# Reordering the weight stream of a two-layer trunk and loading the next attention's first group within it

**Profiler page.** One profiled execution on the slowest core, in us unless ns is written; L12 is line 12 of the kernel. 1 busy time (PEld: TensorE's weight loads), 2 busy tenths in 40 slices (PEclk: granted clock), 3 DMA queues, 4 the chain that ended last, 5 costly groups with the idle time before them and its releaser, 6 DMA issues. The chain is left out here.

```text
span 1563.3 us, 25211 instructions; the slowest of 8 cores (1549.3 to 1563.3 us)
## 1 busy us (share of the span) xinstructions
PE 1364.6 (87%) x9952; PEld 1229.1 (79%) x9952; DVE 794.6 (51%) x1523; ACT 630.4 (40%) x1160; POOL 281.1 (18%) x318
## 2 busy tenths in 40 slices
PE   3799999987897488879789999999998886887997
PEld 1699988876665265579789999999998885667997
DVE  1576643124454855766864545465335743653431
ACT  1565432125555642254553343344443532433320
POOL 0121110013100204122320111012333131410000
PEclk9799999998998699989899999999999998998999
DMA  9797632369856557674342232244456547616994
GB/s 267 245 284 232 211 114 91 114 201 283 263 172 191 169 178 231 185 221 144 123 132 90 78 92 78 89 125 137 147 155 135 149 138 200 170 27 181 293 304 141
DMA packets 113350, 264.91 MB, mean 169 GB/s; under 512 B 11408, under 2 KB 60784, under 8 KB 113104
## 3 DMA queue, kind: packets, MB, share of 16 engines
q1 hardware_dynamic: 85536, 212.59, 45.8%
q10 hardware_dynamic: 22096, 33.53, 7.4%
q0 software_dynamic: 5600, 17.17, 3.3%
HBM read 240.50 MB, written 22.74 MB: 168 GB/s over the span
## 5 line engine op out<-in xcount | busy, mean ns | idle before, releaser
L2954 PE MATMUL body_ps<-body_region,body_w_hi 128*128 128x388 f32 (+1 forms) x2496 | 530.9, 315 | 26.0 <-DVE body_w_lo L3068 17.1
L2954 PEld LDWEIGHTS body_ps<-body_region,body_w_hi 128*128 128x128 f32 x2496 | 411.5, 192 | 29.4 <-issue 13.7
L2954 PE MATMUL body_ps<-body_region,body_w_lo 128*128 128x388 f32 (+1 forms) x1248 | 355.1, 314 | 0.0
L1577 PE MATMUL proj_ps<-proj_area,proj_w_hi 128*128 128x512 f32 (+2 forms) x1040 | 254.3, 344 | 3.6 <-POOL proj_area L1742 3.4
L2954 PEld LDWEIGHTS body_ps<-body_region,body_w_lo 128*128 128x128 f32 x1248 | 224.0, 192 | 0.0
L3068 DVE TENSOR_TENSOR body_w_lo<-body_raw,body_w_hi 128x1024 fp32r<-128x1024 f32 (+1 forms) x132 | 159.8, 1212 | 89.5 <-ACT body_w_hi L2976 89.5
L1577 PEld LDWEIGHTS proj_ps<-proj_area,proj_w_hi 128*128 128x128 f32 x1040 | 182.9, 191 | 23.2 <-issue 3.7
L2976 ACT ACTIVATE body_w_hi<-body_raw 128x1024 fp32r<-128x1024 f32 (+1 forms) x132 | 135.6, 1029 | 85.7 <-PE body_ps L2954 40.9
L1577 PE MATMUL proj_ps<-proj_area,proj_w_lo 128*128 128x512 f32 (+2 forms) x520 | 167.6, 342 | 0.0
L3178 DVE SCALAR_TENSOR_TENSOR body_wide<-body_ps,pcol,body_wide 128x255 f32<-128x255 f32 (+1 forms) x176 | 89.3, 547 | 134.0 <-ACT body_wide L3048 132.8
L3048 ACT ACTIVATE body_wide<-body_ps,pcol 128x388 f32<-128x388 f32 (+1 forms) x88 | 51.4, 616 | 149.9 <-PE body_ps L2954 149.9
(11 more groups left out here) (343 smaller groups left out, 1930.1 us busy)
## 6 DMA issues: line engine op xcount, KB each, us to landing
body_raw<-in_w_up SPq DMA_DIRECT2D x60, 512.0 KB, 4.0
ring<-in_w_up SPq DMA_DIRECT2D x44, 512.0 KB, 5.4
gla_w_mod<-in_w_mod ACTq DMA_DIRECT2D x14, 1536.0 KB, 10.0
proj_w_raw<-in_w_a SPq DMA_DIRECT2D x41, 512.0 KB, 5.0
body_raw<-in_w_dn SPq DMA_DIRECT2D x32, 512.0 KB, 4.1
ring<-in_w_dn SPq DMA_DIRECT2D x16, 704.0 KB, 6.3
na_w_mod<-in_w_mod ACTq DMA_DIRECT2D x7, 1536.0 KB, 11.0
na_bias<-in_na_bias SPq DMA_DIRECT2D x8, 1280.0 KB, 12.3
```

The costliest lines, as they stand in the source:

```text
L1577: m = pe.matmul(ps[t % 3][:, at:at + n], wt[t % CUT_W][:, K * P:(K + 1) * P], h, start=(K == 0 and i == 0), stop=(K == KD - 1 and i == 2))
L2954: m = pe.matmul(at(j, s), wt[n % CUTS][:, w], h[s][:, K, :], start=(opens(t, K) and i == 0), stop=(shuts(t, K) and i == 2))
```

**Old kernel.**

| what | value |
|---|---|
| time, median of 3 | 1560.67 us (1558.41 to 1565.43) |
| profiled execution | 1565.09 us, span 1563.3 us (slowest core, core 1) |
| spans of the cores | 1549.3 to 1563.3 us |
| granted TensorE clock, mean | 0.938 to 0.944 |
| PE busy | 1364.6 us (87%) |
| DVE / ACT / POOL busy | 794.6 (51%) / 630.4 (40%) / 281.1 (18%) us |
| L2954, stream matmuls, high / low weights | 530.9 us x2496 / 355.1 us x1248 |
| L3068, DVE, low weights | 159.8 us x132 |
| L2976, ACT, high weights | 135.6 us x132 |

**Computes.**

```python
for i in range(DEPTH):
    hl = modulate(rmsnorm(xl, g_mix_pre[i]), m_l[0], m_l[1])
    hc = modulate(rmsnorm(xc, g_mix_pre[i]), m_c[0], m_c[1])
    if i % 2 == 0:   # layer 0: neighbourhood attention and gated linear attention
        yc, yl = mixer_na_gla(...)
    else:            # layer 1: sliding-window attention, rotary positions, sink logits
        yc, yl = mixer_swa(...)
    xl = xl + m_l[2] * rmsnorm(yl @ w_out[i], g_mix_post[i])
    hl = modulate(rmsnorm(xl, g_ffn_pre[i]), m_l[3], m_l[4])
    xl = xl + m_l[5] * rmsnorm(conv_ffn(hl, w_up[i], conv_w[i], conv_b[i], w_down[i]), g_ffn_post[i])
    if need_ctx:     # layer 0 only
        (the same for xc)

def conv_ffn(h, w_up, conv_w, conv_b, w_down):
    u = h @ w_up
    (convolution of width 3 over tokens, plus conv_b)
    gate, val = jnp.split(u, 2, axis=-1)
    return (jax.nn.silu(gate) * val) @ w_down
```

**Change tried.** LEAD goes from 8 to 10. The two near chains get later offsets for their means, squares and norms. A near down block is read in four runs (6, 6, 5, 5 tiles) instead of three (8, 6, 8). The projection into layer 1 is put into another order: before `in, query, query` four times and then the four context blocks; after, four near blocks, four queries, four context blocks, four queries. During the last four queries SyncE loads the first group of the sliding attention into tiles placed ahead, behind waits on the stores it reads from; the last four query blocks' stores are waited for only by the third group's load.

```diff
-LEAD = 8
+LEAD = 10
...
-    for b in range(KV_BLOCKS):
-        jobs += [("in", b, (0,))] + [("query", KV_BLOCKS + QUERIES * b + n, (0,)) for n in range(QUERIES)]
-    jobs += [("in", b, (1,)) for b in range(KV_BLOCKS)]
+    EARLY = QUERIES * KV_BLOCKS - 4
+    queries = [("query", KV_BLOCKS + n, (0,)) for n in range(QUERIES * KV_BLOCKS)]
+    jobs += [("in", b, (0,)) for b in range(KV_BLOCKS)] + queries[:EARLY] + [("in", b, (1,)) for b in range(KV_BLOCKS)] + queries[EARLY:]
...
-    starts = lambda j: [*range(LEAD, FT, KC), *range(0, LEAD, KC)] if jobs[j][0] == "down" and 0 in jobs[j][2] else \
-        list(range(0, depth[jobs[j][0]], KC))
-    steps = [(j, a, min(a + KC, depth[jobs[j][0]])) for j in range(J) for a in starts(j)]
+    NEAR_RUNS = [(LEAD, (LEAD + FT) // 2), ((LEAD + FT) // 2, FT), (0, LEAD // 2), (LEAD // 2, LEAD)]
+    runs = lambda j: NEAR_RUNS if jobs[j][0] == "down" and 0 in jobs[j][2] else \
+        [(a, min(a + KC, depth[jobs[j][0]])) for a in range(0, depth[jobs[j][0]], KC)]
+    steps = [(j, a, z) for j in range(J) for a, z in runs(j)]
...
-    chains = [(1, first_of("out", 0), 4, 0), (0, first_of("up", 1), 6, 0), (0, first_of("down", 1), 6, 1), (1, first_of("in", 0), 4, 1)]
-    scale_at = [([2] * 4 + [3] * 4, [2] * KD)[s] for s, _, _, _ in chains]
-    square_at = [([4, 4, 4, 5, 5, 5, 6, 6], [3] * 4 + [4] * 4)[s] for s, _, _, _ in chains]
-    norm_at = [([8, 8, 9, 9, 10, 10, 11, 11], [6] * 4 + [7] * 4)[s] for s, _, _, _ in chains]
+    chains = [(1, first_of("out", 0), 4, 0), (0, first_of("up", 1), 8, 0), (0, first_of("down", 1), 8, 1), (1, first_of("in", 0), 4, 1)]
+    mean_at = [(1, 0)[s] for s, _, _, _ in chains]
+    scale_at = [([3] * 4 + [4] * 4, [2] * KD)[s] for s, _, _, _ in chains]
+    square_at = [([5, 5, 5, 6, 6, 6, 7, 7], [3] * 4 + [4] * 4)[s] for s, _, _, _ in chains]
+    norm_at = [([10, 10, 11, 11, 12, 12, 13, 13], [6] * 4 + [7] * 4)[s] for s, _, _, _ in chains]
...
-                        if t == t0:
+                        if t == t0 + mean_at[c]:
                             means(c, 0)
-                        if t == t0 + 1:
+                        if t == t0 + mean_at[c] + 1:
                             broadcast(c, 0)
...
+def swa_queries(net, queue, g, q, q_sw, done):
+
+    rows, base = GROUP * HEAD, 2 * KV * HEAD
+    qr = net.proj1_d[base + g * rows:base + (g + 1) * rows, EDGE_AT:EDGE_AT + EDGED]
+    queue.dma_start(q[:], qr.rearrange("(c p) t -> p c t", c=2)).then_inc(done, 16)
+    swap = qr.rearrange("(c h two) t -> two h c t", c=2, two=2)
+    for odd in range(2):
+        queue.dma_start(q_sw[odd::2], swap[1 - odd]).then_inc(done, 16)
...
+def swa_keys(net, queue, g, h, k, k_sw, done):
+
+    kr = net.proj1_d[g * HEAD:(g + 1) * HEAD, :]
+    kswap = kr.rearrange("(h two) t -> two h t", two=2)
+    at = h * (P // 2)
+    queue.dma_start(k[at:at + P // 2, :], kr).then_inc(done, 16)
+    for odd in range(2):
+        queue.dma_start(k_sw[at + odd:at + P // 2:2, :], kswap[1 - odd]).then_inc(done, 16)
...
+def swa_values(net, queue, g, vt, done):
+
+    queue.dma_start(vt[:], net.proj1_d[(KV + g) * HEAD:(KV + g + 1) * HEAD, :]).then_inc(done, 16)
...
-                sp.wait_ge(x2_stored, 16)
-                sp.wait_ge(mm, first_of("in", 1) + 1)
-                for dst, src in ((net.rope_q, net.rope_q_d), (net.rope_k, net.rope_k_d), (net.swa_mask, net.swa_mask_d)):
-                    sp.dma_start(dst[:], src.rearrange("n p t -> p n t")).then_inc(net.swa_const_in, 16)
-                sp.dma_start(net.swa_sinks[:], net.swa_sink[0:1, :].to_broadcast([P, SWA_HEADS])).then_inc(net.swa_const_in, 16)
+                    if t == first_of("in", 1) + 4:
+                        sp.wait_ge(x2_stored, 16)
+                        sp.wait_ge(mm, first_of("in", 1) + 1)
+                        for dst, src in ((net.rope_q, net.rope_q_d), (net.rope_k, net.rope_k_d), (net.swa_mask, net.swa_mask_d)):
+                            sp.dma_start(dst[:], src.rearrange("n p t -> p n t")).then_inc(net.swa_const_in, 16)
+                        sp.dma_start(net.swa_sinks[:], net.swa_sink[0:1, :].to_broadcast([P, SWA_HEADS])).then_inc(net.swa_const_in, 16)
+                sp.wait_ge(stored[0], base[0] + 16 * 3)
+                sp.wait_ge(stored[1], base[1] + 16 * 2)
+                sp.wait_ge(stored[2], base[2] + 16 * 3)
+                swa_queries(net, sp, 0, net.swa_q, net.swa_q_sw, net.swa_in)
+                for h in range(2):
+                    swa_keys(net, sp, 0, h, net.swa_k, net.swa_k_sw, net.swa_in)
+                swa_values(net, sp, 0, net.swa_vt, net.swa_in)
                 for n in range(LAST, len(plains)):
-                    store(sp, n).then_inc(last_stored, 16)
-                sp.wait_ge(last_stored, 16 * 4)
+                    store(sp, n).then_inc(net.late_queries, 16)
...
                     if banded:
+                        if g == 2:
+                            sp.wait_ge(net.late_queries, 16 * 4)
                         load_queries(sp, g)
...
                 if banded:
-                    load_queries(sp, 0)
-                    load_keys(sp, 0, 0)
                     load(1)
...
-                else:
-                    load_keys(act, 0, 1)
-                    load_values(act, 0)
                 values(0)
```

More of the change, by code:

```diff
@@ L840, in attention_stage @@
             rope_q, rope_k, mask, sink_all = net.rope_q, net.rope_k, net.swa_mask, net.swa_sinks
-        q, k = two("q", [P, CHUNKS, QT]), two("k", [P, KT])
-        vt = two("vt", [VC, KT])
+        if banded:
+            q, k, vt = ([first, sb(f"{name}_{n}1", shape)] for first, n, shape in (
+                (net.swa_q, "q", [P, CHUNKS, QT]), (net.swa_k, "k", [P, KT]), (net.swa_vt, "vt", [VC, KT])))
+        else:
+            q, k, vt = two("q", [P, CHUNKS, QT]), two("k", [P, KT]), two("vt", [VC, KT])
         runs = [slice(2, 2 + BAND), slice(NEAR, T0), slice(1, 3 + BAND, BAND + 1)] if banded else [slice(0, TOK)]
@@ L853, in attention_stage @@
         if banded:
-            q_sw, k_sw = two("q_sw", [P, CHUNKS, QT]), two("k_sw", [P, KT])
+            q_sw, k_sw = [net.swa_q_sw, sb(f"{name}_q_sw1", [P, CHUNKS, QT])], [net.swa_k_sw, sb(f"{name}_k_sw1", [P, KT])]
             sink8 = sb(f"{name}_sink8", [P, SWA_HEADS + KV])
@@ L870, in attention_stage @@
         ps_y = pb(f"{name}_ps_y", [P, 512])
-        ld = [sem(f"ld{r}") for r in range(2)]
+        ld = [net.swa_in if banded else sem("ld0"), sem("ld1")]
         bias_in = [sem(f"bias_in{r}") for r in range(2)]
@@ L953, in load_queries @@
         def load_queries(queue, g):
[L954 to L959, removed]
-        def load_keys(queue, g, h):
[L962 to L967, removed]
+            swa_queries(net, queue, g, q[g % 2], q_sw[g % 2], ld[g % 2])
+        def load_keys(queue, g, h):
+            swa_keys(net, queue, g, h, k[g % 2], k_sw[g % 2], ld[g % 2])
         def load_values(queue, g):
-            queue.dma_start(vt[g % 2][:], v_d[(KV + g) * HEAD:(KV + g + 1) * HEAD, :]).then_inc(ld[g % 2], 16)
+            swa_values(net, queue, g, vt[g % 2], ld[g % 2])
         with nc.Block() as block:
@@ L2759, in body_stage @@
         sb, pb, sem = sbuf(nc, ctx), psum(nc, ctx), sems(nc, net, name)
-        x, wide = sb(f"{name}_x", [P, KD, T0]), sb(f"{name}_wide", [P, 6 * T0])
-        sqj = [sb(f"{name}_sq{r}", [P, NEAR]) for r in range(2)]
+        x, total, wide = sb(f"{name}_x", [P, KD, T0]), sb(f"{name}_total", [P, T0]), sb(f"{name}_wide", [P, 6 * T0])
         h_query = sb(f"{name}_h_query", [P, KD, EDGED])
         w_hi = [sb(f"{name}_w_hi{r}", [P, KC * P], F32R) for r in range(2)]
-        sb(f"{name}_filler", [P, net.gla_first_cols - (KD + 6) * T0 - 2 * NEAR - KD * EDGED - 2 * KC * P])
+        sb(f"{name}_filler", [P, net.gla_first_cols - (KD + 7) * T0 - KD * EDGED - 2 * KC * P])
         sb(f"{name}_first", [P, (RAWS * KC * P + KD * CTXN)])
@@ L2768, in body_stage @@
         region = sb(f"{name}_region", [P, REGION], F32R)
-        total = sb(f"{name}_total", [P, T0])
+        sqj = [sb(f"{name}_sq{r}", [P, NEAR]) for r in range(2)]
         w_hi += [sb(f"{name}_w_hi2", [P, KC * P], F32R)]
@@ L2806, in body_stage @@
         net.stores = [n + len(range(r, LAST, 4)) for r, n in enumerate(net.stores)]
-        last_stored = sem("last_stored")
         (whi, wlo, mm, y_hi_s, y_lo_d, y_lo_p, evac, summed_j, conv1, tapped, gated, out_ready, hid_hi_s, hid_lo_s, ctx_hi_s, ctx_lo_s,
@@ L3333, in trunk @@
             net.swa_mask, net.swa_sinks = first("swa_mask", [P, 2, SWA_KEYS]), first("swa_sinks", [P, SWA_HEADS])
-            net.swa_first_cols = 2 * (EDGED + T0 + SWA_KEYS) + SWA_HEADS
-            assert net.swa_first_cols <= KD * T0
-        net.swa_const_in = ctx.enter_context(nc.semaphore("swa_const_in"))
+            net.swa_q, net.swa_q_sw = first("swa_q", [P, 2, EDGED]), first("swa_q_sw", [P, 2, EDGED])
```

(4 more changed lines are left out.)

**After the run.** New time over old: 0.9956, so close to no change.

The changed kernel takes 1555.24 us (median of 17) against 1561.34 us (median of 17 of the kernel before, run beside it). The ratio of the two is 0.9956, 95% interval 0.9937 to 0.9975: 0.44% faster, or some 6.9 us (3.9 to 9.8).

The account below looks back on a forecast made before the run. The prediction took stage "body" as a PE-bound stream and its handover to the sliding attention as waiting for data. Its terms, 8 + 5 + 1 - 1 = 13 us less, gave 1547.5 us, range 1538 to 1556.

Parts of the forecast that it names:

- Handover: From stream to sliding attention: first group loaded while four query blocks run, about 8 us, so 8 us less on the path.
- the rotation can start 2 to 3 us after the last matmul: At the handover to the sliding attention: rotation starts 2 to 3 us after the last matmul instead of 11.
- Projection: Context chain: most of its 5.27 us wait goes, PE waits some 4 us for context rows; 1 us net gain.
- PE will wait some 4 us for them: In the projection: context rows are needed after eight jobs instead of twelve, so PE waits some 4 us.
- Near chains: Up and down projections: one more step of slack for the sums of squares takes 2 to 3 us from each; 5 us.
- More weight steps: In the stream: two more leading pairs and shorter down runs add weight steps, not matmuls; about 1 us of cost.
- The forecast that it would be slower by starved engines: In stream: extra split steps and squeezed context normalisation starve PE by 20 us, 13 gained; 1569 us; chance of slower 0.03.

**Why the gain was half of what was forecast.**

The forecast was 1547.5 us, 13 us less, from four terms: 8 us at the handover to the sliding attention, 5 us from the two near chains' later sums, 1 us net in the projection, and 1 us of cost for more weight steps. The change was faster, by 0.44% (1555.24 us against 1561.34). The time lies inside the forecast range of 1538 to 1556 us, but the gain is half of the forecast, and below the 0.5% that had been given a chance of 0.85.

**The main cause of the outcome.** Three things moved, on the mean of the eight cores of one execution each. The later offsets of the near chains shorten the up product by 3.6 us and the context down product by 3.0. The handover is 5.5 us shorter. Against them the projection is 2.9 us longer, since its new order puts the context blocks closer to the normalisation that feeds them, and the engines that normalise are held up by a weight rounding. That leaves 9.2 us of the 13, and 6.9 (3.9 to 9.8) in the timed slowest core. Against the forecast of 13, the projection came out 3.9 us worse than forecast and the handover 2.5 us worse; the near chains and the weight steps came out 2.6 us better. The projection is thus the main reason for the shortfall: one block that took 14.1 us where 2.8 are its matmuls.

How far each part reaches the time of the slowest core isn't settled. The later offsets alone, with the old projection order and the old handover, gave 0.9957 of the time before (0.9940 to 0.9974) with 8 leading pairs on one chip, and 1.0006 (0.9976 to 1.0037) with 10 on another. The mean over the eight cores is the steadier figure: 6.5 us less than before with 8 pairs, 3.1 us less with 10.

**Handover, 8 us forecast, 5.5 measured: mis-sized.** That the kernel waited there for data and not for an engine was right: with the first group's loads put back into the attention stage, the stretch from the last projection matmul to the first scores grew from 9.2 to 13.4 us. The step of this term that failed is "the rotation can start 2 to 3 us after the last matmul": it started 3.2 to 6.7 us after it, 5.3 on average. The forecast counted the four queries' 8 us as free for the loads, but the loads began only 5.5 us before the last matmul's end. SyncE's queue has the last weight load ahead of them, which waits for the first of the four queries, and behind it the wait for a context store that lands late: on the slowest core GpSimd's issue at 1296.31 took 0.54 us, its data 5.6 us, and the first load was issued at 1302.02. On that core the ten issues take 7.1 us, and the four last stores 2.0 us more in the same queue, so that the stage ended up to 4.8 us after the last matmul. With those stores moved to ScalarE the first work of the new stage began 2.1 us after the last matmul instead of 4.0, and the scores 8.6 us after it instead of 9.2, since the landing of the loads, at 4.6 us, binds next. The Trainium skill says of such timelines (Perfetto Trace Analysis, DMA Instruction — SWDGE (GPSIMD)) that the profiled end of a GpSimd transfer is the end of writing its descriptors and not of moving its data; the trace agrees, with 0.54 us for the instruction and a median of 3.1 us to landing over the 96 projection stores of the eight cores (1.9 to 8.4).

**Projection, 1 us less forecast, 2.9 us more measured: the step that failed most.** The step is "PE will wait some 4 us for them". The forecast had seen that the context rows would be needed after eight jobs instead of twelve, and put the wait at 4 us, against 5.3 us saved at the mean. The saving came in part: the wait for the mean went from 5.27 to 1.23 us on the slowest cores, and from 4.4 to 1.2 on the mean of the eight. But the first context block took 14.1 us for matmuls that take 2.8 on other blocks: 7.6 us of idle time instead of 4, and the rest because TensorE, after 5 us without work, ran at half its clock (granted 0.50, that is 1.2 GHz) for the next 9.5 us on the slowest core. What the forecast missed is the order inside the two helping engines. In each step ScalarE and VectorE first round the weights of two steps ahead and then do the chain's piece, and behind three short queries those weights land late. So the root lay ready at 1270.8 while VectorE stood until 1276.7 behind a weight rounding that waited for a DMA. With only these two pieces swapped the block took 8.0 us, with 3.1 us of idle time, and the projection 55.8 us instead of 59.7. The shorter distance alone was therefore not the reason. The Trainium skill states (PSUM — Partial Sum Buffer, Engine vs sequencer instructions) that the queues of ScalarE, VectorE and GpSimdE are strictly first in, first out; the trace agrees, with VectorE idle for 7.45 us ahead of a rounding, the last 5.3 of them while the normalisation behind it was ready.

**Near chains, 5 us forecast, 6.6 measured in one pair of traces: the wait was right, the way to the gain only in part.** The forecast took 2 to 3 us off each of the two waits for the second mean. They fell by 3.0 us each, from 4.67 to 1.72 us in the up product and from 4.79 to 1.77 in the down product (mean of eight cores). But the same shift made PE wait for the roots that GpSimd takes from the means, 2.4 us in the up product (0.1 before) and 1.5 in the down product (none before), so all idle time in the up product fell by only 1.8 us. The forecast had no term for this, nor for what made up for it: after the shorter waits TensorE stood at half clock for 13.7 us of the up product, for 20.1 before. That the sum came out near 5 is in part luck. The gain of the up product repeats: seven kernels with the new offsets, one of them with LEAD 8, took 337.5 to 339.8 us where the one trace of the kernel before has 342.0. That of the down product is less certain: those kernels took 77.5 to 80.2 us against 80.5, so it is 0.3 to 3.0 us. LEAD 10 has no part in it that shows: with LEAD 8 and the later offsets the up product took 338.1 us, with LEAD 10 and the same offsets 337.5.

**More weight steps, 1 us of cost forecast, none measured.** The near down product took 93.3 us with three runs for a block and with four. VectorE needs 1.2 us for a full rounding and less for a short one, and PE 2.7 us for a run of five tiles and 3.2 for one of six (93.3 us over 32 steps is 2.9), so the eight added steps fall into time that VectorE had.

**The forecast that it would be slower by starved engines (1569 us)** had its mechanism right in one place (its own terms, 20 us lost and 13 gained, give 1568): the context normalisation did starve PE, but for 11.3 us in one block, of which the kernel before had already paid most elsewhere (8.7 us for a query that takes 1.8 elsewhere, with the wait for the mean in it).

What stays open: how much of the handover's gain reaches the time of the slowest core. Without the early loads the ratio was 0.9982 (0.9944 to 1.0019), with them 0.9956 (0.9937 to 0.9975), from different sets of runs, and the intervals overlap. On the mean of the eight cores the gains of the stretches do arrive, as far as this can be seen: the change without the early loads took 1555.7 us, the change with the two pieces swapped 1546.9 on the same chip, 8.8 us less, where the handover and the projection together were 8.9 us shorter. Why the kernel with the offsets and 10 leading pairs alone came out at 1.0006 on its slowest core is open too. In its trace two cores at a mean clock of 0.925 took 7 to 11 us longer than the others behind the stream, in code that no edit touched; but cores below 0.93 are as frequent in the kernel before (eight of 20 executions, against three of eight), so they explain the scatter and not the ratio.

**What to carry to other kernels.**

When work is moved closer to its consumer, count the distance in the helping engines' own order, not in jobs of the main engine: an item that is ready still waits behind a neighbour that waits for a transfer. A window for early loads is as long as what is left of it once the issuing queue is free and the stores that they read have landed; and the issues themselves, 0.4 to 0.6 us each here and one of 1.5, belong into the sum, with whatever stands behind them. Where the metric is the slowest of eight cores and the cores scatter by over 10 us, a gain of 5 us is seen in the stretches of the trace, and in the mean over the cores, long before it is seen in the time. And when a wait is shortened, look for the next one: here the wait for a sum fell by 3 us and waits for the roots took up to 2.4 of them.

**What the runs showed of the hardware.**

- A pause of 5 us on TensorE was followed by 9.5 us at a granted clock of 0.50; a block with 7.6 us of idle time took 11.3 us longer than one without.
- GpSimd's stores took 0.54 us as instructions and 1.9 to 8.4 us to land (median 3.1, 96 stores). With the last of them issued 0.6 us after the last matmul, the next stage's GpSimd work began 5.7 to 7.2 us after it, on each of eight cores 2.16 us after that store had landed; with the same stores on ScalarE's queue it began at 2.1 on average.
